# Token rows for the experts gathered on TensorE, and three light experts in place of four

## What was changed

The buffer `x_rows` is gone, with its zeroing, the scatter and all loads from it. The normalized rows `hn` stay in SBUF, and for each later expert a selection matrix is built on VectorE from ranks sorted by token count (`ranks_by_count`, `chain_select`, `few_select`), with which TensorE gathers the rows (`gather_rows`, `few_gather_rows`), already transposed. For that the counting of tokens and the order of experts stand ahead of expert 0's gather, and the scaling of `hn` on ScalarE comes after its first unit. The light experts are the places 2, 4 and 6; place 7 is now a chain expert, so that five experts are split and three are light, and the first light unit comes in after 6 units of expert 0 in place of 8.

```diff
-SMALL = (2, 4, 6, 7)
+SMALL = (2, 4, 6)
...
-FEW_FROM, FEW_ALONE = 8, 12
+FEW_FROM, FEW_ALONE = 6, 12
...
-            def send_rows():
-
-                pool.wait_ge(xidx_ready, 1)
-                pool.wait_ge(hn_rows, 2)
-                pool.wait_ge(x_zero, 16 * E)
-                for t in range(TT):
-                    for a in range(2):
-                        pool.indirect_dma_start(x_d[:, :], bass.IndirectOffsetOnAxis(ap=xidx[:, a, t:t + 1], axis=0),
-                                                hn[:, t * D:(t + 1) * D], None).then_inc(x_sent, 16)
-
-            def load_rows(p, e):
-
-                if l_no(p) > 1:
-                    pool.wait_ge(xr_tr, 2 * (l_no(p) - 1))
-                pool.dma_start(back[2][:, 0:D], rows_in(x_d, E * P, e)).then_inc(x_back[0], 16)
-
-            def few_load_rows(p, e):
-
-                if few_no(p) > 0:
-                    pool.wait_ge(few_rows_tr, 2 * few_no(p))
-                for n in range(2):
-                    pool.dma_start(back[3][n * FEW:(n + 1) * FEW, 0:512],
-                                   rows_in(x_d, E * P, e)[0:FEW, n * 512:(n + 1) * 512]).then_inc(x_back[1], 16)
-
-            send_rows()
             pool.wait_ge(y_zero, 16 * MIDDLE)
             pool.wait_ge(order_ready, 1)
-            pool.wait_ge(x_sent, 64)
             order = [0] + [pool.value_load(otab[0:1, 1 + BY_COUNT[p]:2 + BY_COUNT[p]], min_val=1, max_val=MIDDLE)
                            for p in range(1, E)]
-            few_load_rows(SMALL[0], order[SMALL[0]])
-            load_rows(CHAIN[1], order[CHAIN[1]])
             for p, j in IN_USE:
-                if (p, j) == (0, FEW_FROM):
-                    few_load_rows(SMALL[1], order[SMALL[1]])
-                if p in SMALL:
-                    n = few_no(p)
-                    if j == 2 * SLICES + 6 and n + 2 < len(SMALL):
-                        few_load_rows(SMALL[n + 2], order[SMALL[n + 2]])
-                    if j == FFN_UNITS - 1 and p != SMALL[-1]:
-                        few_store_rows(p, order[p])
-                else:
-                    n = l_no(p)
-                    if j == 2 * SLICES + 2 and n + 2 < len(CHAIN):
-                        load_rows(CHAIN[n + 2], order[CHAIN[n + 2]])
-                    if j == FFN_UNITS - 1:
-                        store_rows(p, order[p])
-            pool.wait_ge(xr_tr, 2 * (len(CHAIN) - 1))
-            pool.wait_ge(few_rows_tr, 2 * len(SMALL))
+                if j == FFN_UNITS - 1 and p in CHAIN:
+                    store_rows(p, order[p])
+                elif j == FFN_UNITS - 1 and p != SMALL[-1]:
+                    few_store_rows(p, order[p])
...
-            act.wait_ge(rs_ready, 2 * ROOTS)
-            for n in range(2):
-                act.wait_ge(hg_ready, n + 1)
-                for t in range(TT):
-                    at = slice(t * D + n * 512, t * D + (n + 1) * 512)
-                    ins = nc.scalar.activation(hn[:, at], xs[:, at], ACT.Copy, scale=rn[:, t:t + 1])
-                ins.then_inc(hn_rows, 1)
+
+            def normed_rows():
+
+                act.wait_ge(rs_ready, 2 * ROOTS)
+                for n in range(2):
+                    act.wait_ge(hg_ready, n + 1)
+                    for t in range(TT):
+                        at = slice(t * D + n * 512, t * D + (n + 1) * 512)
+                        ins = nc.scalar.activation(hn[:, at], xs[:, at], ACT.Copy, scale=rn[:, t:t + 1])
+                    ins.then_inc(hn_rows, 1)
...
             def few_rows_whole(p):
 
-                act.wait_ge(few_rows_tr, 2 * few_no(p) + 2)
-                for n in range(2):
-                    to = few_X[:, :, :].rearrange("p (h c) n -> p h c n", h=2)[:, :, 2 * n:2 * n + 2, :]
-                    of = ps[:, FEW_ROWS, 256 * n:256 * n + 256].rearrange("p (a h n) -> p h a n", a=2, h=2)
-                    nc.scalar.activation(to, of, ACT.Copy).then_inc(few_rows, 1)
+                act.wait_ge(few_rows_tr, few_no(p) + 1)
+                nc.scalar.activation(few_X[:, :, :], ps[:, FEW_ROWS, :].rearrange("p (c n) -> p c n", c=KC), ACT.Copy)\
+                    .then_inc(few_rows, 1)
...
 
             gathered_hi(0)
             for p, j in IN_USE:
+                if (p, j) == (0, 1):
+                    normed_rows()
                 if (p, j) == (0, FEW_FROM - 1):
                     few_rows_whole(SMALL[0])
...
+            def count_tokens():
+
+                for t in range(TT):
+                    last = nc.tensor.matmul(ps[:, 5, 0:E], ones[:, :], routed[:, t, :], start=t == 0, stop=t == TT - 1)
+                last.then_inc(counted, 1)
...
-            keep_busy(3)
+            count_tokens()
+            keep_busy(2)
...
-            def count_tokens():
-
+            def gather_rows(p):
+
+                pe.wait_ge(hn_rows, 2)
+                pe.wait_ge(chain_sel, l_no(p))
+                for n in range(2):
+                    for t in range(TT):
+                        for a in range(4):
+                            at = t * D + (4 * n + a) * P
+                            last = nc.tensor.matmul(ps[:, rows_bank(p) + n, a * P:(a + 1) * P], hn[:, at:at + P],
+                                                    sel[:, t * SEQ:t * SEQ + P], start=t == 0 and a == 0,
+                                                    stop=t == TT - 1 and a == 3)
+                    last.then_inc(xr_tr, 1)
+
+            def few_gather_rows(p):
+
+                pe.wait_ge(hn_rows, 2)
+                pe.wait_ge(few_sel, few_no(p) + 1)
                 for t in range(TT):
-                    last = nc.tensor.matmul(ps[:, 5, 0:E], ones[:, :], routed[:, t, :], start=t == 0, stop=t == TT - 1)
-                last.then_inc(counted, 1)
-
-            def rows_T(p):
-
-                pe.wait_ge(x_back[0], 16 * l_no(p))
-                for n in range(2):
-                    for a in range(4):
-                        c = 4 * n + a
-                        last = transpose(ps[:, rows_bank(p) + n, a * P:(a + 1) * P], back[2][:, c * P:(c + 1) * P])
-                    last.then_inc(xr_tr, 1)
-
-            def few_rows_T(p):
-
-                pe.wait_ge(x_back[1], 32 * few_no(p) + 32)
-                for n in range(2):
-                    for c in (2 * n, 2 * n + 1):
-                        last = transpose(ps[:, FEW_ROWS, c * P:(c + 1) * P], back[3][:, c * P:(c + 1) * P])
-                    last.then_inc(few_rows_tr, 1)
+                    for c in range(KC):
+                        at = t * D + c * P
+                        last = nc.tensor.matmul(ps[:, FEW_ROWS, c * FEW:(c + 1) * FEW], hn[:, at:at + P],
+                                                sel[:, t * SEQ + P:t * SEQ + P + FEW], start=t == 0 and c == 0,
+                                                stop=t == TT - 1 and c == KC - 1)
+                last.then_inc(few_rows_tr, 1)
 
...
-                    if j == 0 and isinstance(p, int) and p == 0:
-                        count_tokens()
                     return
                 if u == 2 and scatter_at is None and p != CHAIN[-1]:
-                    rows_T(CHAIN[l_no(p) + 1])
+                    gather_rows(CHAIN[l_no(p) + 1])
...
                 if u == 6 and few_no(p) + 1 < len(SMALL):
-                    few_rows_T(SMALL[few_no(p) + 1])
+                    few_gather_rows(SMALL[few_no(p) + 1])
...
             gather(1)
             for p, j in IN_USE:
                 if (p, j) == (0, FEW_FROM - 2):
-                    few_rows_T(SMALL[0])
+                    few_gather_rows(SMALL[0])
                 if p in SMALL:
                     few_unit(p, units_of(p), j)
                 else:
...
+            def ranks_by_count():
+
+                for t in range(TT):
+                    ins = tt(pair[:, 2 * t], pair[:, 1], rank[:, t, 1:E].unsqueeze(1).to_broadcast([P, MIDDLE, MIDDLE]), ALU.mult)
+                link(ins)
+                link(reduce(rank_by[:, :, 0:MIDDLE], pair[:, 0::2], AX.X, ALU.add))
+
+            def chain_select(p):
+
+                if l_no(p) > 1:
+                    dve.wait_ge(xr_tr, 2 * (l_no(p) - 1))
+                else:
+                    dve.wait_ge(gat, 2)
+                for t in range(TT):
+                    r = rank_by[:, t, BY_COUNT[p]:BY_COUNT[p] + 1]
+                    ins = ts(sel[:, t * SEQ:t * SEQ + P], iota, r, None, ALU.is_equal)
+                ins.then_inc(chain_sel, 1)
+
+            def few_select(p):
+
+                if few_no(p) > 0:
+                    dve.wait_ge(few_rows_tr, few_no(p))
+                for t in range(TT):
+                    r = rank_by[:, t, BY_COUNT[p]:BY_COUNT[p] + 1]
+                    for n in range(2):
+                        at = t * SEQ + P + n * FEW
+                        ins = ts(sel[:, at:at + FEW], iota[:, 0:FEW], r, None, ALU.is_equal)
+                ins.then_inc(few_sel, 1)
 
...
-            row_indices()
+            expert_order()
             dve.wait_ge(rs_ready, 2 * ROOTS)
```

(55 more changed lines are left out.)

## The computation

```python
def swiglu(x, w1, w3, w2):
    return (jax.nn.silu(x @ w1) * (x @ w3)) @ w2

def moe(hn, w_router, w1, w3, w2):          # 8 experts, w1 and w3 1024 x 2816, w2 2816 x 1024
    t = hn.reshape(B * S, D)
    logits = (t @ w_router).astype(jnp.float32)
    top_v, top_i = lax.top_k(logits, TOP_K)
    top_w = jax.nn.softmax(top_v, axis=-1)
    combine = jnp.sum(jax.nn.one_hot(top_i, N_EXPERTS) * top_w[..., None], axis=1)
    out = jnp.zeros_like(t)
    for e in range(N_EXPERTS):
        out = out + combine[:, e:e + 1] * swiglu(t, w1[e], w3[e], w2[e])
    return out.reshape(B, S, D)
```

## Where the time went without the edit

| | before |
|---|---|
| median of 3 runs | 1230.48 us (1229.08 to 1231.83) |
| the profiled execution | 1229.87 us, span 1228.3 us |
| TensorE matmul busy | 1187.9 us, 97% of the span |
| VectorE busy | 733.4 us, 60% |
| ScalarE busy | 594.6 us, 48% |
| moved by the DMA queues | 393.70 MB, mean 321 GB/s |
| share of the chain that ended last | PE 70%, DMA 22% |
| mean granted TensorE clock | 0.991 of full speed |

### Its profile

One profiled execution on the slowest core, in us unless ns is written; L12 is line 12 of the kernel. 1 busy time (PEld: TensorE's weight loads), 2 busy tenths in 40 slices (PEclk: granted clock), 3 DMA queues, 4 the chain that ended last, 5 costly groups with the idle time before them and its releaser, 6 DMA issues.

```text
span 1228.3 us, 15383 instructions
## 1 busy us (share of the span) xinstructions
PE 1187.9 (97%) x6195; PEld 898.8 (73%) x6195; DVE 733.4 (60%) x753; ACT 594.6 (48%) x649; POOL 81.5 (7%) x78
## 2 busy tenths in 40 slices
PE   9999999999999999996999999999999998999996
PEld 7878888888888878885777666777567775667762
DVE  6867766565545766766666645565555654646542
ACT  6667435444336566454545444444454443544420
POOL 0600002000000600011000000000000000000001
PEclk9999999999999999998999999999999998999999
DMA  9753558855545544379899999999999999999996
GB/s 375 300 199 119 188 180 285 329 191 184 194 171 181 193 163 148 110 301 342 312 428 426 428 408 428 428 427 428 428 408 429 428 427 429 422 414 430 428 428 284
DMA packets 38235, 393.70 MB, mean 321 GB/s; under 512 B 4704, under 2 KB 4704, under 8 KB 9504
## 3 DMA queue, kind: packets, MB, share of 16 engines
q1 hardware_dynamic: 34672, 374.83, 76.2%
q0 software_dynamic: 3344, 17.57, 3.8%
q10 hardware_dynamic: 144, 0.26, 0.1%
HBM read 386.62 MB, written 13.90 MB: 326 GB/s over the span
## 4 chain that ended last, share of the span: by engine, by line
PE 70%; DMA 22%; DVE 3%; issue 2%; ACT 2%; POOL 1%; POOLq 0%; SPq 0%; DVEq 0%; ACTq 0%
PE ps L628 18%; PE ps L630 17%; PE ps L629 17%; DMA ring<-in_pairs 13%; PE ps L1767 12%; DMA raw<-in_pairs 5%; PE ps L1300 3%; DVE wl L623 2%; DMA ring<-in_lasts 2%; ACT wh L605 1%; DMA x_rows<-hn,xidx 1%; DMA cols<-x_rows 1%; POOL rst L766 1%; PE ps L1359 1%; DMA raw<-in_boot 0%
## 5 line engine op out<-in xcount | busy, mean ns | idle before, releaser
L623 DVE TENSOR_TENSOR wl<-raw,wh 128x2048 fp32r<-128x2048 f32 x162 | 372.8, 2308 | 244.4 <-ACT wh L605 244.0
L605 ACT ACTIVATE wh<-raw 128x2048 fp32r<-128x2048 f32 x162 | 310.0, 1917 | 273.3 <-PE ps L630 164.2
L628 PE MATMUL ps<-wh,XT 128*128 128x512 f32 x856 | 341.9, 399 | 0.3 <-DVE wl L623 0.3
L630 PE MATMUL ps<-wh,XT 128*128 128x512 f32 x856 | 334.3, 391 | 0.0
L629 PE MATMUL ps<-wl,XT 128*128 128x512 f32 x856 | 334.0, 390 | 0.0
L628 PEld LDWEIGHTS ps<-wh,XT 128*128 128x128 f32 x856 | 161.1, 188 | 51.1 <-issue 17.8
L623 DVE TENSOR_TENSOR wl<-ring,wh 128x2048 fp32r<-128x2048 f32 x56 | 127.8, 2290 | 108.5 <-ACT wh L605 108.4
L630 PEld LDWEIGHTS ps<-wh,XT 128*128 128x128 f32 x856 | 160.9, 188 | 34.5
L629 PEld LDWEIGHTS ps<-wl,XT 128*128 128x128 f32 x856 | 161.2, 188 | 31.2
L605 ACT ACTIVATE wh<-ring 128x2048 fp32r<-128x2048 f32 x56 | 107.0, 1915 | 108.8 <-DMA ring<-in_pairs 67.8
L1767 PE MATMUL ps<-raw,few_X 128*64 128x256 f32 x832 | 95.5, 382 | 4.7 <-DMA raw<-in_pairs 4.7
(11 more groups left out here) (301 smaller groups left out, 1133.5 us busy)
## 6 DMA issues: line engine op xcount, KB each, us to landing
raw<-in_pairs SPq DMA_DIRECT2D x76, 2048.0 KB, 17.1
ring<-in_pairs SPq DMA_DIRECT2D x52, 2048.0 KB, 17.2
raw<-in_units SPq DMA_DIRECT2D x86, 1024.0 KB, 5.0
raw<-in_lasts SPq DMA_DIRECT2D x6, 1024.0 KB, 15.8
x_rows<-in_zeros POOLq DMA_DIRECT2D x8, 512.0 KB, 8.9
y_rows<-in_zeros POOLq DMA_DIRECT2D x7, 512.0 KB, 21.5
raw<-in_boot SPq DMA_DIRECT2D x5, 512.0 KB, 8.5
y_rows<-xs POOLq DMA_DIRECT2D x4, 512.0 KB
```

Source lines behind the costliest of these rows:

```text
L605: nc.scalar.activation(wh[:, U.split_slot(j), :], U.raw(j), ACT.Copy).then_inc(hi_ready, 1)
L623: nc.vector.tensor_tensor(wl[:, s, :], U.raw(j), wh[:, s, :].bitcast(F32), ALU.subtract).then_inc(lo_ready, 1)
L628: nc.tensor.matmul(o, xh, bh, start=start, stop=False)
L630: return nc.tensor.matmul(o, xl, bh, start=False, stop=stop)
```

## Timing with the edit

New time over old: 1.012, so slower.

The changed kernel takes 1245.38 us (1244.79 to 1246.24, 4 runs) against 1231.01 us (1229.08 to 1231.83, 4 runs) for the kernel before: a ratio of 1.012, 95% interval 1.0102 to 1.0137. It is slower by 14.4 us. The profiled execution took 1244.79 us with a span of 1243.1 us; the helpers' lines moved (L628 to L630 are now L621 to L623, L1767 is L1728, L605 is L598, L623 is L616).

A forecast was written before the change was run, and what follows sets the result against it. TensorE's mean unit of 2.6 us was to bound the expert stage, against 2.44 us of loading. Added work less 11.6 us of row wait and clock and 18 us of waits gave +21 us, shaded to +15: 1245 us, 1234 to 1253.

The forecast's parts named there:

- The wait of 10.3 us for rows that went through DRAM (the row wait) goes: Expert stage: TensorE no longer stands some 10.3 us for rows that went out to DRAM and back.
- TensorE sheds the 18 us of other waits: From 700 us on, TensorE's short waits for weights go: 26.3 us idle, less 8 us put in the tail, so 18 us.
- weights could be in up to 17 us earlier: Weight loading: up to 17 us sooner, 11 us of row traffic and 6.8 us of idle queues removed.
- The fifth split expert, 31.4 + 1.2 - 3 us: On TensorE: 33 units at 2.75 in place of 1.80 us, 1.2 us of transposes, 3 us back from fewer alternations.
- The 3 us for fewer changes between the two kinds of unit: On TensorE: fewer alternations between light and split units give back 3 us.
- The gathers, 11.6 + 8.4 us over the transposes: On TensorE: four full gathers against three transpose sets add 11.6 us, three light gathers against four sets 8.4 us.
- shaded the forecast down by 6 us: The sum of +21 us was lowered to +15, because a light gather moves half the columns and may be cheaper.
- The clock: TensorE's slower clock behind the row wait, 0.87 over 10 us or 1.3 us, would be removed.
- Scaling the rows on ScalarE after unit 0 costs 1 us: Expert 0: scaling the rows on ScalarE after its first unit may add 1 us.
- the unshaded sum, +21 us: All terms added before shading, +21 us if TensorE sheds every weight wait.

## Afterwards

### Why the prediction was right

The forecast was 1245 us, some 14 us slower than before; measured were 1245.38 us and 14.4 us. The main cause of the measured outcome: the change puts about 47 us of work on TensorE, some 27 us of it for the fifth split expert and some 20 us for the gathers net of the transposes that they replace, and only about 32 us of waits, slow clock and small gains could be given up for it. The kernel before lay on the line between two limits, TensorE and the weight loads, and the changed kernel is wholly on TensorE's side. Three runs show it: with nearly half of the weight bytes left out the changed kernel took 1245.2 us, unchanged, while the kernel before took 1201.9 us in place of 1229.9; and with the later gathers cut to a stand-in the changed kernel took 1222.9 us.

The account of the two profiled spans, 1228.3 and 1243.1 us, +14.8 us (the tail is what comes behind the last unit of the last expert):

| | us |
|---|---|
| the wait for rows from DRAM (10.3 to 0) | -10.3 |
| the other waits of TensorE outside the tail (18.0 to 1.9) | -16.1 |
| slower clock behind the two longest waits (1.6 + 3.1) | -4.7 |
| first unit 0.8 us earlier, tail 10.4 to 10.0 us | -1.2 |
| what is left: TensorE's own work | +47.1 |

Point by point:

- *The wait of 10.3 us for rows that went through DRAM (the row wait) goes.* Right, all of it. With the way of the rows changed alone, four light experts kept, the kernel took 1222.1 us against 1228.6: 6.4 us faster. That is less than the 22.3 us of waits it removed, since it pays 20 us of gathers for them.
- *TensorE sheds the 18 us of other waits, since its mean unit becomes 2.6 us against 2.44 us of loading.* Right: 16.1 us went. That weights could be in up to 17 us earlier, which the forecast also named, brought nothing: even nearly half of them left out did not shorten the changed kernel. These waits can be given up only once. Either part of the change alone takes most of them: with the gathers alone 6.0 us of waits were left, and with the fifth split expert alone 0.5 us beside the row wait. That is why the parts do not add up: -6.4 and +6.2 us alone, but +14 us together.
- *The fifth split expert, 31.4 + 1.2 - 3 us (the longer units, transposes, and fewer changes between light and split units).* Somewhat too large. Put alone into the kernel before, it costs 6.2 us, because waits and slow clock swallow the rest: by its trace TensorE got 27.1 us more to do. The changed kernel with half loads and the one with four light experts, both with gathers and on one chip, differ by 1245.2 - 1222.1 = 23.1 us, by 4.1 us of waits and by 1.7 us of slow clock ahead of the four-light kernel's tail (0.76 over 7.1 us): 28.9 us. So it is 27 to 29 us. The 3 us for fewer changes between the two kinds of unit were not tried by themselves.
- *The gathers, 11.6 + 8.4 us over the transposes.* Right in sum: cutting them gave back 22.5 us with an estimated 2.4 us of stand-ins left in place, and the transposes they replace took 4.4 us at 0.11 us each, so 20.5 us. But the reason for which I shaded the forecast down by 6 us, that a light gather with half the columns may be cheaper, was wrong. It takes 3.49 us, as much as a full one: 32 weight loads of 128 columns, 0.109 us each, with 64 moving columns as with 128. The Trainium skill (TensorE: Matmul & The Clock Gate, "LDWEIGHTS (loading the stationary operand)") gives a load as the stationary columns divided by 1.2 per ns, which is an estimate of 107 ns here, and the trace agrees. That the loads set the pace is inferred from this; no run made them shorter.
- *The clock.* A missed term. I took 1.3 us behind the row wait, where it was 1.6 us, and nothing behind a 3.8 us wait at 1030 us. The 10 us behind that one ran at 0.69 of full speed, 3.1 us lost, and the changed kernel has no such stretch there.
- *Scaling the rows on ScalarE after unit 0 costs 1 us.* Right: the scaling stands on ScalarE between the first units' high halves, and TensorE then waits 0.9 us, once, for a low half.

So the unshaded sum, +21 us, was too high by the clock (3.1 us), TensorE's own work, mostly the split expert (2.5 us), and the earlier start and shorter tail of the profiled execution (1.2 us), and too low by 0.6 us of waits. That makes +14.8 us. The shading by 6 us, made for the wrong reason, happened to cover these. The forecast rested on the right mechanism; its last few us were luck.

The first unit started 0.8 us earlier in the changed kernel's trace, but by 0.7 us in that of the kernel before with only the fifth split expert too, where nothing ahead of that unit differs. So the earlier start is not shown to come from the change. Not separated: the first light unit after 6 units in place of 8, and the token counts ahead of expert 0's gather.

### What to carry to other kernels

When two limits lie within a few per cent of each other, price a change by the work it adds and by the waits that this work can replace, and count each wait once. Here one part gave 6.4 us and the other cost 6.2 us alone, and together they cost 14 us, because both had been spending the same waits. A run with half of the loads left out tells at once whether the loads set the pace, and a second of the kernel before tells how much there is to spend. In a gather by matmul with the wide operand stationary, gathering 64 rows in place of 128 did not make it cheaper: both kinds have the same 32 weight loads and took 3.49 us.

### What the runs showed of the hardware that was not expected

- A float32 matmul that gathers is recorded twice, and the pair costs 0.218 us (3.49 us for 16) with 64 moving columns and with 128. Two weight loads of 128 columns at 0.109 us each fill this time.
- The trip of the rows through DRAM hangs on what passes beside it: the last of the four scatters landed in 10.29 us and the load in 9.78 us beside full weight loads, and in 6.98 and 7.30 us with nearly half of the weight bytes left out.
- A single 3.8 us wait inside an otherwise busy stretch of TensorE was followed by 10 us at 0.69 of the clock, 3.1 us lost, nearly as much as the wait itself. The price did not follow the length of the wait: the row waits of 10.3, 10.2 and 4.5 us (before, with five split experts, with half loads) were followed by estimated losses of 1.6, 2.7 and 2.2 us, and one of 2.4 us by 1.7 us.
